# Branch B's bias: VectorE writes it into the score banks ahead of the score product, and the rows of branch B are split between heads

**Profile.** How to read it: one execution, slowest core, us unless ns; L and a number is a source line. 1 busy time by engine, 2 the same in 40 slices (tenths; PEclk the granted TensorE clock), 3 DMA queues, 4 the chain that set the end, 5 groups by cost and what they waited for, 6 DMA issues and landing times.

```text
span 2445.1 us, 55543 instructions; the slowest of 8 cores (2418.0 to 2445.1 us)
## 1 busy us (share of the span) xinstructions
PE 2340.0 (96%) x16939; PEld 1216.9 (50%) x17232; DVE 1089.9 (45%) x2218; ACT 1276.8 (52%) x2233; POOL 495.5 (20%) x710
## 2 busy tenths in 40 slices
PE   5999999999799999999999999999999999999998
PEld 3555444454455555555555555545555554555443
DVE  3434211131445554455455545464546464546542
ACT  2323276554466565656665656556556554665111
POOL 2111011130221331123122302230123022202200
PEclk9999999999899999999999999999999999999999
DMA  9799566787997473347344724463447346533462
GB/s 206 145 191 178 105 201 164 189 207 190 204 191 168 160 236 116 125 143 237 118 132 140 257 93 137 141 252 111 127 129 253 116 142 206 180 100 116 178 196 104
DMA packets 153377, 402.57 MB, mean 165 GB/s; under 512 B 16288, under 2 KB 58528, under 8 KB 151056
## 3 DMA queue, kind: packets, MB, share of 16 engines
q1 hardware_dynamic: 107136, 308.49, 39.2%
q0 software_dynamic: 45968, 90.51, 18.8%
HBM read 362.20 MB, written 88.64 MB: 184 GB/s over the span
## 4 chain that ended last, share of the span: by engine, by line
PE 87%; DMA 8%; issue 2%; ACT 1%; DVE 1%; SPq 0%; POOL 0%; ACTq 0%; DVEq 0%; POOLq 0%
PE psf L1286 25%; PE psf L1183 13%; PE psf L1301 12%; PE psf L1237 8%; PE psf L1144 7%; PE psf L1265 5%; DMA sgG<-g_scr 3%; PE psf L1249 3%; PE psf L1094 2%; PE psf L1067 2%; PE psf L1091 2%; PE psf L1079 2%; DMA g_scr<-gst 2%; PE psf L1154 2%; DMA Wqb<-w_qb 1%
## 5 line engine op out<-in xcount | busy, mean ns | idle before, releaser
L1373 ACT ACTIVATE Pt<-psf,cst 128x512 bf16<-128x512 f32 x1160 | 715.9, 691 | 274.3 <-PE psf L1183 191.0
L1286 PE MATMUL psf<-mT,Wr 128*128 128x512 bf16 x2703 | 633.4, 379 | 12.1 <-issue 4.3
L1286 PEld LDWEIGHTS psf<-mT,Wr 128*128 128x128 bf16 x2816 | 258.2, 98 | 330.4 <-issue 60.2
L1183 PE MATMUL psf<-kvv,Pt 128*128 128x129 bf16 x5664 | 399.1, 221 | 4.7 <-DVE acc L1537 2.6
L1183 PEld LDWEIGHTS psf<-kvv,Pt 128*128 128x128 bf16 x5664 | 349.4, 98 | 105.6 <-issue 44.8
L1376 ACT ACTIVATE Pt<-psf 128x512 bf16<-128x512 f32 x444 | 243.4, 600 | 228.2 <-PE psf L1183 92.8
L1301 PE MATMUL psf<-Wr,hidT 128*128 128x512 bf16 x1344 | 320.8, 379 | 7.5 <-ACT Pt L1373 1.7
L1505 DVE SCALAR_TENSOR_TENSOR psf<-wtab,psf 128x512 f32<-128x512 f32 x256 | 163.9, 690 | 187.5 <-PE psf L1144 187.5
L1237 PE MATMUL psf<-Zt,Wg 128*128 128x512 bf16 x989 | 231.6, 381 | 2.9 <-ACT gst L1391 1.0
L1144 PE MATMUL psf<-qn,kvk 64*128 64x512 bf16 x708 | 216.4, 381 | 8.5 <-ACT gst L1391 3.4
L1144 PE MATMUL psf<-qs,kvk 64*128 64x512 bf16 x708 | 216.5, 381 | 2.5 <-DVE sgG L1593 1.8
(11 more groups left out here) (127 smaller groups left out, 2219.7 us busy)
## 6 DMA issues: line engine op xcount, KB each, us to landing
Wr<-w_scr SPq DMA_DIRECT2D x316, 512.0 KB, 4.7
g_scr<-gst SPq DMA_DIRECT2D x128, 256.0 KB, 4.8
sgG<-g_scr SPq DMA_DIRECT2D x64, 512.0 KB, 11.5
w_scr<-w_units POOLq DMA_DIRECT2D x40, 512.0 KB, 15.8
kvv<-v_scr POOLq DMA_DIRECT2D x16, 1032.0 KB, 6.5
xt<-x SPq DMA_DIRECT2D x32, 512.0 KB, 9.4
kvk<-k_scr POOLq DMA_DIRECT2D x32, 512.0 KB, 5.9
h<-x SPq DMA_DIRECT2D x32, 512.0 KB, 6.3
```

Source lines behind the costliest of these rows:

```text
L1183: ins = pe.matmul(PS3[:, 4 + qb // 2, at:at + 129], lhsT=pt[:, qb * 128:(qb + 1) * 128], rhs=va, start=(x["first"] and qb in (0, 2)), stop ...
L1286: ins = pe.matmul(bank(rbank(name)), lhsT=w[:, c * 256 + f % 2 * 128:c * 256 + (f % 2 + 1) * 128], rhs=mT[:, c, :], start=(c == 0), stop=( ...
L1373: act.activation(out=Pt[u["e"] % NPT][:, :], in_=sbank(u), func=AF.Exp, scale=0.125, bias=cst[:, col:col + 1]).then_inc(a_p, 1)
```

**Timings so far.**

| of the profiled execution | |
|---|---|
| its own time | 2446.68 us |
| span, the slowest of 8 cores | 2445.1 us (2418.0 to 2445.1 us) |
| TensorE matmul busy | 2340.0 us (96%) |
| VectorE busy | 1089.9 us (45%) |
| ScalarE busy | 1276.8 us (52%) |
| GpSimd busy | 495.5 us (20%) |
| chain that ended last, by engine | PE 87%, DMA 8%, issue 2%, ACT 1%, DVE 1% |
| of it, the identity products (L1154) | 2% |
| granted TensorE clock of the cores | 0.994 to 0.998 |

**Task.**

```python
# differential attention (branch A): 4 heads, two score maps each, ALiBi bias, all keys
s1 = einsum('bqhd,bkhd->bhqk', q1, k1) * scale + bias
attn = softmax(s1) - lam * softmax(s2)
# windowed attention (branch B): 8 heads in 2 key groups, 3 key blocks of 128 around the query block, 16 meta keys
bias = -slopes * dist
s = einsum('bnqgrd,bnkgd->bngrqk', q, k) * scale + bias
s = where(visible, s, -inf)
p = exp(s - m)
denom = sum(p) + exp(sink - m)
y_b = (p / denom) @ v
merged = sigmoid(ga) * (y_a @ w_ba) + sigmoid(gb) * (y_b @ w_bb)
h = h + merged @ w_o
h = h + (silu(n(h) @ w_gate) * (n(h) @ w_up)) @ w_down
```

**Patch.** The score product of a branch B unit no longer follows a product with the identity. VectorE copies the unit's bias table into the bank (the "seed") as soon as the bank's last holder is gone and the scheduler has placed a seed step there, and the score product, with start=False, adds to it. The scheduler places a seed when unseeded units stand in the next two pairs and fewer than SEED_HELD = 5 banks are held; a seed takes only a bank whose last holder is of certain kinds. A score visit of branch B can start only when its units are seeded. The four rows of branch B in a tile are split: two after two of the heads, two after all four (ROWS_AFTER). The leads of the fill (LEADS) differ too.

```diff
-LEADS = (0.201, 0.06, 0.1, 0.126, 0.124, 0.12, 0.157, 0.04)
+LEADS = (0.16, 0.235, 0.094, 0.118, 0.125, 0.12, 0.163, 0.071)
 HEADS = (3, 2, 1, 0)
-BLOCKS_AT = (4, 4, 4, 4, 4, 4, 4, 4)
+ROWS_AFTER = (2, 2, 4, 4)
+SEED_HELD = 5
+SEED_B, SEED_D = "v", None
...
+                u["seed"] = SEED_B if u["br"] == "B" else SEED_D if u["bias"] else None
...
         for hi in range(5):
-            if hi == BLOCKS_AT[T]:
-                blocks_of(T)
+            blocks_of(T, [4 * T + r for r in range(4) if ROWS_AFTER[r] == hi])
...
+    def seed(self, u):
+
+        b = min((i for i in range(6) if self.whole[i]), key=lambda i: self.bank[i])
+        u["bank"], free, u["behind"] = b, self.bank[b], self.token[b]
+        self.bank[b] = 1e9
+        self.ready["free"] = free
+        self.steps.append(("seed", u))
+        self.ready["seed", u["e"]] = self.run(dict(a="act", v="dve")[u["seed"]], ["free"], dict(a=0.49, v=0.6)[u["seed"]]) + 0.2
...
+            if a < len(pairs) and self.may(("s", pairs[a])):
+                group = [u for p in pairs[a:a + KMAX] for u in p["units"] if p["T"] == pairs[a]["T"] and p["br"] == pairs[a]["br"]]
+                unseeded = [u for u in group if u["seed"] and ("seed", u["e"]) not in self.ready]
+                held = sum(t > 1e8 for t in self.bank)
+                if unseeded and held < SEED_HELD and any(w and t <= now for w, t in zip(self.whole, self.bank)):
+                    self.seed(unseeded[0])
+                    continue
...
                     for p in v["pairs"]:
                         for u in p["units"]:
-                            bank_free(u["behind"])
-                            pe.matmul(sbank(u), lhsT=ident[:, :], rhs=bwt[:, u["ty"], u["g"], :],
-                                      start=True, stop=False, skip_group_check=True)
-                    for p in v["pairs"]:
+                            pe.wait_ge(v_seed, u["ns"])
...
-            if k == "b":
+            if k == "seed" and st[1]["seed"] == "v":
+                u = st[1]
+                ve.wait_ge(*holder_gone(u["behind"]))
+                if u is first_seed:
+                    ve.wait_ge(d_bwt, 16)
+                ve.tensor_copy(out=sbank(u), in_=bwt[:, u["ty"], u["g"], :]).then_inc(v_seed, 1)
+            elif k == "b":
```

More of the change, by code:

```diff
@@ L123, in attention_tables @@
     grp = nbias = half = 0
+    seeded = dict(a=0, v=0)
     def add_pairs(chunk, row_of):
@@ L135, in add_pairs @@
                 u["e"] = len(units)
+                u["seed"] = SEED_B if u["br"] == "B" else SEED_D if u["bias"] else None
+                if u["seed"]:
+                    u["bias"] = False
+                    seeded[u["seed"]] += 1
+                    u["ns"] = seeded[u["seed"]]
                 if u["bias"]:
@@ L164, in head_of, with blocks_of @@
             pairs[-1]["pass_end"] = (T, h, s)
-    def blocks_of(T):
+    def blocks_of(T, rows):
         nonlocal grp
         seq = []
-        for i in range(4 * T, 4 * T + 4):
+        for i in rows:
             kinds = ([(0, i - 1)] if i > 0 else []) + [(1, i)] + ([(2, i + 1)] if i < 31 else [])
@@ L182, in blocks_of @@
             add_pairs(seq[at:at + 4], lambda u: u["g"])
-        pairs[-1]["blocks_end"] = True
+        if rows:
+            pairs[-1]["row_end"] = True
+        if rows and rows[-1] % 4 == 3:
+            pairs[-1]["blocks_end"] = True
     for T in range(8):
         for hi in range(5):
-            if hi == BLOCKS_AT[T]:
-                blocks_of(T)
+            blocks_of(T, [4 * T + r for r in range(4) if ROWS_AFTER[r] == hi])
             if hi < 4:
@@ L288, in __init__ @@
         self.token = [None] * 6
+        self.whole = [False] * 6
         self.of = {}
@@ L301, in run, with take @@
         return t
-    def take(self):
+    def take(self, whole=True):
         b = min(range(6), key=lambda i: self.bank[i])
@@ L308, in take @@
         self.bank[b] = 1e9
+        self.whole[b] = whole
         return b, t, token
+    def seed(self, u):
[5 more added lines that the diff above has]
+        self.ready["seed", u["e"]] = self.run(dict(a="act", v="dve")[u["seed"]], ["free"], dict(a=0.49, v=0.6)[u["seed"]]) + 0.2
     def give(self, b, t, token):
@@ L318, in fitting @@
         n = 1
-        while n < len(pairs) and "pass_end" not in pairs[n - 1] and "blocks_end" not in pairs[n - 1]:
+        while n < len(pairs) and "pass_end" not in pairs[n - 1] and "row_end" not in pairs[n - 1]:
             n += 1
@@ L324, in fitting @@
         for i in range(n):
-            width = sum(len(p["units"]) for p in pairs[:i + 1])
-            t = free[width - 1]
+            width = sum(not u["seed"] for p in pairs[:i + 1] for u in p["units"])
+            if any(u["seed"] and ("seed", u["e"]) not in self.ready for u in pairs[i]["units"]):
+                break
+            t = max([free[width - 1] if width else 0.0] + [self.ready["seed", u["e"]] for u in pairs[i]["units"] if u["seed"]])
             if t > 1e8 or (i > 0 and t > begin + 0.216 * i + SLACK):
@@ L365, in cost @@
             v = st[1]
-            return 0.19 + 0.216 * len(v["pairs"]) + (0.216 * len(v["units"]) if v["br"] == "B" else 0.0)
+            return 0.19 + 0.216 * len(v["pairs"]) + (0.216 * len(v["units"]) if v["br"] == "B" and not SEED_B else 0.0)
         if k == "v":
@@ L385, in emit @@
                 for u in p["units"]:
+                    if u["seed"]:
+                        t = max(t, rd["seed", u["e"]])
+                        continue
                     u["bank"], free, u["behind"] = self.take()
                     t = max(t, free)
-                if v["br"] == "B":
+                if v["br"] == "B" and not SEED_B:
                     t += 0.216 * len(p["units"])
@@ L464, in emit @@
             if first:
-                self.of[name], rd["bank"], self.behind[name] = self.take()
+                self.of[name], rd["bank"], self.behind[name] = self.take(k not in ("yt", "bt", "tr"))
             b = self.of[name]
@@ L941, in build_nc @@
     t_job, a_free, v_free = sem("t_job"), sem("a_free"), sem("v_free")
+    v_seed = sem("v_seed")
     d_gst = [sem(f"d_gst{i}") for i in range(4)]
@@ L955, in build_nc @@
     ring, ring_no = ring_tables(steps)
+    first_seed = [st[1] for st in steps if st[0] == "seed" and st[1]["br"] == "B"][0]
     NCONST = 9
     GLAST = ring["G", 7, 7, 1]["j"]
-    first_b = min(v["m"] for v in visits if v["br"] == "B")
     pv_of = {x["e"]: x["v"] for x in pvs if not x["meta"]}
@@ L979, in freed, with holder_gone @@
         return ring[name]["free"][1]
+    def holder_gone(behind):
+        what, which = behind
+        if what == "e":
+            return a_p, which
+        return (a_free if ring[which]["free"][0] == "a" else v_free), freed(which)
     def gate_slot(T, f):
@@ L1101, in bank_free @@
         def bank_free(behind):
[L1103 to L1111, removed]
+            if behind is not None:
+                pe.wait_ge(*holder_gone(behind))
         def claim(name):
@@ L1139, in program_tensor @@
                         for u in p["units"]:
-                            bank_free(u["behind"])
+                            if u["seed"]:
+                                pe.wait_ge(v_seed, u["ns"])
+                            else:
+                                bank_free(u["behind"])
                         for u in p["units"]:
@@ L1144, in program_tensor @@
                             ins = pe.matmul(sbank(u), lhsT=KV_K[kp % 3][c * 64:(c + 1) * 64, at:at + 128],
-                                            rhs=q[c * 64:(c + 1) * 64, h, :], start=True, stop=True)
+                                            rhs=q[c * 64:(c + 1) * 64, h, :], start=not u["seed"], stop=True,
+                                            skip_group_check=bool(u["seed"]))
                         ins.then_inc(t_s, 1)
                 else:
-                    if v["m"] == first_b:
-                        pe.wait_ge(d_bwt, 16)
                     pe.wait_ge(d_qb, 16 * (T + 1))
```

**Estimate beforehand.** TensorE was taken to bound the kernel nearly everywhere: 2439.2 us less 40.4 us for the removed products is 2398.8 us, plus about 6 us of new idling gives 2405 us, range 2393 to 2428 us.

**After the run.** Change in run time: +0.25%.

The changed kernel takes 2449.06 us against 2443.36 us (medians of 20 runs each); the ratio of the two is 1.0025, 95% interval 1.0014 to 1.0035. The change made the kernel slightly slower, by 0.1 to 0.35%. In some runs one die has a lower granted clock than the other, or both have, and the run takes longer; ratios and all medians from here on leave those runs out (2448.7 against 2442.5 us for this pair).

The account below looks back on a forecast made before the run.

Parts of the forecast that it names:

- 188 products at 0.215 us are 40.4 us: Branch B score units: dropping one identity product each takes 40.4 us off TensorE's chain, 2398.8 us at best.
- TensorE busy 27.59 of 28 us: Branch B's first full stretch: TensorE busy 27.59 of 28 us at full clock, read as TensorE bounding the kernel.
- The copies and the longer hold of the banks give back about 6 us: Branch B units: VectorE copies and later-free banks idle TensorE 30 to 40 ns for each of 188, about 6 us.
- The split of the rows only helps, by giving the copies two stretches: Branch B rows in a tile: split in two, copies meet two stretches and spread over more feed-forward work; no cost given.
- VectorE saturated in the stretches of branch B: Slower case, branch B stretches: banks come free late, TensorE waits 0.3 us per unit, 56 us, making 2455 us.

Follow-up runs that it names:

- the one with only two runs: The kernel before with branch B's rows split and the new leads, identity products kept, no seeds: 2454.2 and 2455.8 us.
- the first set of experiments: Runs of four follow-up kernels (products left out; 128x8 seeds; full seeds in the old order; split and new leads with products); kernel before 2440.0 us.

**Why the prediction was wrong.**

The forecast was 2405 us (2393 to 2428), faster than before; the kernel took 2449 us, 0.25% more than before.

**The main cause: the order of steps that came with the seeds makes TensorE wait for as much as the removed products took.** TensorE's work, counted by starts, fell by 40.9 us, but its idle time rose by 37.4 us (183.5 to 220.9) and the time lost at 1.2 GHz by 4.8 us. Most of the rise, 29 us, is in pauses of 0.16 to 1 us, waits for results of VectorE and of ScalarE above all. A path from the kernel before to the changed one, one step at a time, each the difference of two medians ("leads" are the values of LEADS, which say how far the feed-forward work may fall behind the attention):

| step | us |
|---|---|
| the 188 identity products left out, nothing in their place, order as before | -27.3 (2440.0 to 2412.7) |
| branch B's rows split and the new leads, still no bias work | +22.2 (to 2434.9) |
| the scheduler's list made with seeds in it, each of 128x8 elements | +5.6 (to 2440.5) |
| seeds at full length, 128x512 | +8.2 (to 2448.7) |

The values come from three sets of runs, in which the kernel before took 2440.0, 2439.5 and 2442.5 us. Each taken against the kernel before of its own set, the steps are -27.3, +22.7, +5.1 and +5.7 us, which sum to the measured +6.2 us. So a step is good to some 2 to 4 us: the first two stand well clear of that, the last two only just. The path isn't the only one either: with the identity products kept, the split and the new leads cost 15 us, and seeds put in their place then gave back 6 us.

- *188 products at 0.215 us are 40.4 us.* Right as work, mis-sized as time: left out with nothing in their place, in the order of before, they gave 27.3 us. The rest became longer waits (some 11 us more idle time) and time at 1.2 GHz (some 5 us). That the products had covered the time in which other engines made the results now waited for is the likely reason, not shown wait by wait. The prediction read "TensorE busy 27.59 of 28 us" as nothing left to wait for. But a matmul's row lasts 0.379 us against a distance of 0.216 us between starts, so the busy row counts up to 0.16 us of every pause as busy: there were 183.5 us of idle time in a kernel 97% busy. Whether a list made anew without the products would give all 40 us was not tried.
- *The copies and the longer hold of the banks give back about 6 us.* The price of one copy was right (0.685 us measured, 0.683 expected), and so was a crowded VectorE, busy for 14.13 of 16 us in a seeded stretch. The term was about half of what came: the length of the copies cost 6 to 8 us and the list made with seeds 5 to 6 us more, 11 to 14 us together.
- *The split of the rows only helps, by giving the copies two stretches.* This is the step that failed, and the largest loss. The order with split rows and its new leads took 22.2 us more than the order of before, both without any bias work; with the identity products kept it cost about 15 us. Each of the two edits costs alone: the split 25.3 us, the new leads 16.4 us. The prediction gave the reordering no price at all. By the account by starts, idle time went from 191 us with the products left out in the order of before to 210 us with the split and the new leads.
- *VectorE saturated in the stretches of branch B* was named as the strongest way to a slower kernel, with 0.3 us for each unit, 2455 us. The measured time came near it by luck: TensorE waited only 0.6 us in all for seeds, and cutting them from 685 to 160 ns, with the order kept, gave no more than 6 to 8 us (2440.5 us).

The split isn't a mistake by itself. With full seeds and rows together behind the heads the kernel took 2454.3 us, and split with the old leads 2461.5 us; only split and new leads together come to 2448.7 us. With rows together the list made with seeds cost 30.6 us and the length of the copies 11.0 us. The split order cuts the first to 5.6 us and pays 22.2 us for it.

A warning lay in the scheduler itself. Its own simulation of TensorE's list ends 7.6 us later with the split and the new leads than with the order of before (identity products in both), 12.6 us later with the split alone and 10.8 us later with the new leads alone: all three are losses there as on the chip. For the changed kernel it ends 12.4 us earlier (2084.2 to 2071.8 us), where the chip took 6.2 us more.

What costs in a list made with seeds wasn't taken apart: a seed holds one of six banks before its score product, it takes only a bank whose last holder wasn't one of the transposes, and the scheduler moves all other steps around it. The Trainium skill's page "PSUM — Partial Sum Buffer", under The four PSUM rules, states a reason for the second: a VectorE write leaves the bits alone by which a product adds or overwrites, so a product adds to a seed only where an earlier matmul set them. No run here shows it. Nor do the runs tell wait by wait what makes up the 22.2 us; of the 19 us by which idle time rose in that step, 12 are in pauses of 0.16 to 1 us. The longest single wait, for the first tile's gates, is a small part: 11.7 us in the kernel before, 14.3 us in the changed one, and all pauses over 3 us together rose by 6 us of the 37.

**What to carry to other kernels.**

- Where a fixed order of steps is regenerated for a change, price the new order by itself: build it with the old work, or the old order without the work. Here the order cost 22 us of the 27 that removing the work gave. The scheduler's own simulated end, which is known before any run, had the sign of that cost for each reordering without seeds.
- Count TensorE's idle time from the starts of its matmuls, not from its busy share, sort it by the length of the pieces, and check that both traces have all their records. Here 97% busy went with 183.5 us of idle time; 110 us of it, in pieces under 0.16 us, was the same in both kernels, and the loss lay in pauses of 0.16 to 1 us. Missing records hid a fall of 25.6 us in busy time.
- A table of the parts taken one by one (bias work by order) shows what a single undo does not: the new leads cost 16 us in one order and gave 13 us in another.

**What the runs showed that was not expected.**

- A third of a pure removal from an engine 97% busy was lost: 40.4 us of products gave 27.3 us.
- Work moved to VectorE at 685 ns a piece, 122 us in all, cost only 6 to 8 us where it was spread over two stretches per tile and 11.0 us where it met one.
- The cores of one execution lie further apart after the change. The mean core took 2426.9 us before and 2429.8 us after, the slowest 2440.0 and 2448.7 us (medians, of the first set of experiments and of the changed kernel's own runs). The distance between the two goes with the new leads: 17.8 to 18.9 us in four of the five kernels that have them (15.1 us in the one with only two runs), 11.4 to 15.2 us in the others. Why is not shown.
